# A routing block whose last gain, first gather and barriers move between VectorE and GpSimd

## The chip, the cores and the metric

One core of a Trainium2 chip runs the whole program. The metric is the device time of one execution in microseconds (us). The engines are named as in the profile: PE is TensorE (PEld its weight load), DVE is VectorE, ACT is ScalarE, POOL is GpSimd, SP is SyncE; the last one issues most of the DMAs, POOL those whose addresses come from a table (indirect DMAs).

## The reference

Two layers over 1,024 tokens of width 1,024, float32. Each layer does `x <- LN(alpha*x + mixer(x))` and then `x <- LN(alpha*x + MoE(x))`. The mixer of layer 0 is sliding-window attention beside a gated delta rule; that of layer 1 is a gated linear recurrence. The mixture routes each token to its best of 4 groups, and in that group to its best two of 8 experts (SwiGLU, inner width 512), so that 2,048 (token, choice) pairs go to 32 experts:

```python
def route(x):                         # x: 1024 tokens x 1024
    g = argmax(x @ rg + rg_b)         # 1 of 4 groups
    e = where(group(e) == g, x @ re + re_b, -inf)
    top2, id2 = top_k(e, 2)           # 2 of the 8 experts of the group
    return id2, softmax(g)[g] * softmax(top2)
for each expert e:                    # rows of e, in blocks of 128
    y = (silu(x_e @ gate_e) * (x_e @ up_e)) @ down_e
out = LN(alpha * x + sum over 2 choices of gate * y)
```

## The kernel before

The tokens stand in 8 row tiles of 128. In each layer four blocks of code follow each other; every block (`nc.Block()`) gives each engine a list of instructions of its own, and at its end all engines meet in a barrier.

**The mixer.** Not touched but for its barriers.

**`mix_and_route`**, the routing block. For each tile PE multiplies by the output projection; DVE adds the residual and takes the statistics of the LayerNorm (`normalise`, in two halves `hf`), ACT and DVE apply mean and root (for the last tile, `LAST` = 7, half each: ACT L1934, DVE L1807), DVE multiplies by the gain (`gain`, L1814), POOL adds the shift (`shift` on POOL, L1627), and SP stores the row to DRAM (`h_rows`). For the routing PE turns the tile (`turn`, L1669), ACT and DVE copy the turned halves out of PSUM (`evict`, L1940 and L1823), and PE computes the logits (L1680). The choice of experts is made in three batches of tiles, 0 to 3, 4 to 6 and 7: `choose(k)` and `count(k)` on DVE, `rank(k)` on PE (the place of each token within its expert), `place(k)` on DVE (two arrays with ones and token numbers) and `table(k)` on PE, which adds up from those arrays which token stands in which row of which block. The choice of batch 1 stands on DVE between the first and the second half of the last tile's `normalise`. After `table(2)` six small DVE instructions make of the table the source rows (`src_idx`) and the target rows (`dst_idx`). `idle` on PE (L1483) is a number of matrix products whose result nobody reads.

**`expert_blocks`.** 32 blocks of 128 rows and more where an expert has over 128. POOL gathers the rows of a block from DRAM (L2201), PE turns them (`turn_x`, L2239), and ACT splits them into a high part (`take_x`, L2313) and DVE into a low part (`rest_x`, L2363); the weights are split in the same way, piece by piece (ACT `take`, L2309; DVE `rest`, L2358). Each product is then three matrix products (L1488 to L1490). Before the first block DVE also computes with `over.offsets` and `over.firsts` (L2021, L2022) which expert the later blocks have.

**`combine`.** For each tile PE adds the two expert rows of each token, times their gates (L2472), DVE adds the residual (L2517) and the LayerNorm follows.

In what order an engine works is written out by hand. The last lines of PE's list in the routing block are

```python
rank(1)
idle(m, pe, 1, 2)
turn(LAST)
pe.wait_ge(summed, 2 * NT)
table(0)
logits(LAST)
```

## Time and profile before

| | us |
|---|---|
| median of 3 runs | 2235.71 |
| lowest and highest | 2234.79, 2238.24 |
| the profiled execution, its own time | 2233.29 |
| its span in the trace | 2231.4 |
| PE busy | 2108.3 |
| DVE busy | 1700.0 |
| ACT busy | 1399.2 |
| POOL busy | 501.6 |

The busy times belong to the profiled execution and add up what an engine did in the whole span; its mean granted TensorE clock was 0.974 of full speed. The profiled execution was 2.42 us faster than the median of the runs, and 1.89 us of its own time lie outside the span.

### The profile page before, as it was taken

What the parts mean: (1) busy time and instruction counts of PE and PEld (TensorE: products, weight loads), DVE (VectorE), ACT (ScalarE), POOL (GpSimd) and SP (SyncE); (2) the same over time, 40 slices, a digit from 0 to 9 for tenths busy, and PEclk for the clock granted to TensorE, in tenths of its full rate; (3) what the DMA queues carried; (4) which work ended last, traced back from release to release, by engine and by line L of the source; (5) the groups of instructions that cost most, each with busy time, mean ns of one, the idle gap of its engine ahead of it and who ended that gap; (6) DMA issues with size and microseconds to landing.
All of it is one profiled execution on the core that took longest, in us unless ns stands there. A gap on an engine that the chain in (4) does not pass through costs nothing. (4 is left out here: it accounts for less than half of the span.)

```text
span 2231.4 us, 30299 instructions
## 1 busy us (share of the span) xinstructions
PE 2108.3 (94%) x10819; PEld 1701.4 (76%) x10819; DVE 1700.0 (76%) x1797; ACT 1399.2 (63%) x1506; POOL 501.6 (22%) x325
## 2 busy tenths in 40 slices
PE   8999967899899999999997999999799999999996
PEld 7777856867588888888874877767588888888872
DVE  6466474564898999889875775564898889998886
ACT  4345354353478877888866248753478887778762
POOL 0000130011143333333320001101233333333323
PEclk9999989999899999999998999999899999999998
DMA  4222012050499999999954230060399999999966
GB/s 143 85 85 93 22 30 71 10 213 39 183 380 384 380 386 387 395 390 393 386 211 171 95 123 29 19 250 38 148 388 389 380 384 397 380 400 388 387 228 248
DMA packets 135343, 530.59 MB, mean 238 GB/s; under 512 B 37024, under 2 KB 41312, under 8 KB 101728
## 3 DMA queue, kind: packets, MB, share of 16 engines
q1 hardware_dynamic: 116256, 495.92, 58.4%
q0 software_dynamic: 19008, 33.60, 4.0%
q8 instruction: 51, 0.84, 0.2%
q14 instruction: 28, 0.23, 0.0%
HBM read 509.76 MB, written 51.95 MB: 252 GB/s over the span
## 5 line engine op out<-in xcount | busy, mean ns | idle before, releaser
L2358 DVE TENSOR_TENSOR w_lo_e<-raw,w_hi_e 128x2048 fp32r<-128x2048 f32 x192 | 439.1, 2292 | 53.7 <-ACT w_hi_e L2309 48.2
L2309 ACT ACTIVATE w_hi_e<-raw 128x2048 fp32r<-128x2048 f32 x192 | 367.4, 1917 | 124.3 <-PE ps L1490 99.5
L1488 PE MATMUL ps<-w_hi_e,x_hi_e 128*128 128x512 f32 x1024 | 406.1, 397 | 7.9 <-DVE x_lo_e L2363 5.6
L1490 PE MATMUL ps<-w_hi_e,x_lo_e 128*128 128x512 f32 x1024 | 399.8, 390 | 0.0
L1489 PE MATMUL ps<-w_lo_e,x_hi_e 128*128 128x512 f32 x1024 | 399.4, 390 | 0.0
L2358 DVE TENSOR_TENSOR w_lo_e<-raw_more_e,w_hi_e 128x2048 fp32r<-128x2048 f32 x128 | 292.8, 2287 | 47.2 <-ACT w_hi_e L2309 45.4
L2309 ACT ACTIVATE w_hi_e<-raw_more_e 128x2048 fp32r<-128x2048 f32 x128 | 245.7, 1920 | 18.1 <-PE ps L1490 15.4
L2213 POOL DMA_INDIRECT expert_rows<-hT,idx_e x64 | 97.4, 1522 | 668.5 <-ACT hT L2323 668.5
L1488 PEld LDWEIGHTS ps<-w_hi_e,x_hi_e 128*128 128x128 f32 x1024 | 192.8, 188 | 47.1 <-DVE x_lo_e L2363 5.9
L1490 PEld LDWEIGHTS ps<-w_hi_e,x_lo_e 128*128 128x128 f32 x1024 | 192.7, 188 | 41.3
L1489 PEld LDWEIGHTS ps<-w_lo_e,x_hi_e 128*128 128x128 f32 x1024 | 192.9, 188 | 37.9
L1488 PE MATMUL ps<-w_hi_e,hid_hi_e 128*128 128x512 f32 x512 | 199.4, 389 | 3.4 <-ACT hT L2323 3.4
L1490 PE MATMUL ps<-w_hi_e,hid_lo_e 128*128 128x512 f32 x512 | 199.2, 389 | 0.0
L1489 PE MATMUL ps<-w_lo_e,hid_hi_e 128*128 128x512 f32 x512 | 199.2, 389 | 0.0
L2309 ACT ACTIVATE w_hi_e<-hT 128x2048 fp32r<-128x2048 f32 x64 | 122.9, 1921 | 49.5 <-PE ps L1490 49.5
L2358 DVE TENSOR_TENSOR w_lo_e<-hT,w_hi_e 128x2048 fp32r<-128x2048 f32 x64 | 146.2, 2284 | 0.0
L1488 PEld LDWEIGHTS ps<-w_hi_e,hid_hi_e 128*128 128x128 f32 x512 | 96.1, 188 | 23.7 <-issue 3.8
L2209 POOL COPY idx_e<-dst_idx 128x1 int32 (+1 forms) x64 | 112.9, 1764 | 0.1
L1490 PEld LDWEIGHTS ps<-w_hi_e,hid_lo_e 128*128 128x128 f32 x512 | 96.1, 188 | 19.9
L1489 PEld LDWEIGHTS ps<-w_lo_e,hid_hi_e 128*128 128x128 f32 x512 | 96.1, 188 | 19.9
L1627 POOL TENSOR_TENSOR h<-h,ln_o 128x1024 f32<-128x1024 f32 x16 | 38.3, 2391 | 321.4 <-DVE h L1814 321.4
L2197 POOL COPY idx_e<-src_idx 128x1 int32 (+1 forms) x64 | 107.7, 1684 | 0.2 <-DMA hT<-h_rows,src_idx 0.2
(433 smaller groups left out, 4209.6 us busy)
## 6 DMA issues: line engine op xcount, KB each, us to landing
raw<-in_moe_w_up SPq DMA_DIRECT2D x126, 1024.0 KB, 7.9
raw_more_e<-in_moe_w_down SPq DMA_DIRECT2D x64, 1024.0 KB, 7.6
raw_more_e<-in_moe_w_gate SPq DMA_DIRECT2D x62, 1024.0 KB, 7.1
hT<-in_moe_w_gate SPq DMA_DIRECT2D x62, 1024.0 KB
raw<-in_moe_w_down SPq DMA_DIRECT2D x62, 1024.0 KB, 8.6
y_c_e<-expert_rows SPq DMA_DIRECT2D x32, 512.0 KB, 10.4
h_rows<-h SPq DMA_DIRECT2D x24, 512.0 KB, 2.7
w_ch<-in_w_ch SPq DMA_DIRECT2D x21, 512.0 KB, 3.5
```

What stands on the lines that cost most here:

```text
L1488: pe.matmul(out, lhs[0], rhs[0], start=start, stop=False)
L1489: pe.matmul(out, lhs[0], rhs[1], start=False, stop=False)
L1490: return pe.matmul(out, lhs[1], rhs[0], start=False, stop=stop)
L1627: pool.tensor_tensor(h[:, t, :], h[:, t, :], ln[:, 1, :], ALU.add).then_inc(ready, 1)
L2197: pool.tensor_copy(at, m.src_idx[:, bass.ds(b, 1)]).then_inc(idx_src, 1)
L2209: pool.tensor_copy(idx[:, j, 1:2], m.dst_idx[:, bass.ds(b, 1)]).then_inc(idx_dst, 1)
L2213: pool.indirect_dma_start(m.y_dram, bass.IndirectOffsetOnAxis(ap=idx[:, j, 1:2], axis=0), y[:, j, :], None, bounds_check=last_row, oob_is_ ...
L2309: act.activation(w_hi[:, p.split, :], ring[p.raw], ACT.Copy).then_inc(taken, 1)
L2358: v.tensor_tensor(w_lo[:, p.split, :], ring[p.raw], w_hi[:, p.split, :].bitcast(F32), ALU.subtract).then_inc(split, 1)
```

## The change

1. All seven blocks are opened with `no_gpsimd_drain=True`: the barrier at their end no longer drains POOL.
2. The gain of the last tile moves from DVE to POOL, ahead of POOL's shift.
3. POOL issues the first gather (block 0) at the end of the routing block, as soon as the last row is stored and `src_idx` is written (`sources`); the second stands first in the expert block.
4. The choice of batch 1 is split. Its first part stays ahead of the last half of `normalise`; the second choice and `count(1)` (`choose_of_rest(1, 1)`) come behind `normalise`, ahead of `evict(LAST)`. On PE `rank(1)` moves behind `table(0)`.
5. Batch 2 has one tile, and `choose_one` does it with fewer, fused instructions; `place` compares all tiles of a batch in one instruction; a third part in the arrays (the row within the 1,024 tokens) gives a second table, so that PE has twice the table products and DVE three instructions at the end in place of six.
6. In the expert block the split of the first rows of x comes earlier: ACT does `take` 0 and 1, `take_x`, `take` 2; DVE `rest` 0, `rest_x`, `rest` 1, and `over.firsts` later.
7. In `combine` the idle products ahead of the first tile are 10 and not 6 (20 records of the trace in place of 12).

The core of the diff:

```diff
-        with nc.Block() as block:
+        with nc.Block(no_gpsimd_drain=True) as block:
             @block.gpsimd
             def _(pool):
                 pool.wait_ge(s_ln, 32)
                 for t in range(NT):
+                    if t == LAST:
+                        pool.wait_ge(normed, t + 1)
+                        pool.wait_ge(high_normed, 1)
+                        pool.tensor_tensor(by_block(h[:, t, :]), xn[t], by_block(ln[:, 0, :]), ALU.mult).then_inc(gained, 1)
                     pool.wait_ge(gained, t + 1)
                     pool.tensor_tensor(h[:, t, :], h[:, t, :], ln[:, 1, :], ALU.add).then_inc(ready, 1)
+                last_token = pool.to_reg(SEQ - 1)
+                pool.wait_ge(stored, 16 * NT)
+                pool.wait_ge(sources, 1)
+                pool.indirect_dma_start(hT[:, 0, :], None, m.h_dram, bass.IndirectOffsetOnAxis(ap=m.src_idx[:, 0:1], axis=0),
+                                        bounds_check=last_token, oob_is_err=False).then_inc(gathered[0], 16)
...
-                            for part in range(2):
-                                mm = pe.matmul(ps[:, 0, 0:EXPERTS], slot[t][:, x, :], blk[t][:, x, part, :],
+                            for out, parts in enumerate(((2, 1), (0, 1))):
+                                for part in parts:
+                                    mm = pe.matmul(ps[:, out, 0:EXPERTS], slot[t][:, x, :], blk[t][:, x, part, :],
...
-                rank(1)
-                idle(m, pe, 1, 2)
+                idle(m, pe, 0, 2)
                 turn(LAST)
                 pe.wait_ge(summed, 2 * NT)
                 table(0)
+                rank(1)
                 logits(LAST)
...
                         if t == LAST and hf:
                             choose(1)
-                            count(1)
+                            choose_of_rest(1, 0)
...
                 normalise(LAST)
-                gain(LAST)
+                choose_of_rest(1, 1)
+                count(1)
                 evict(LAST)
                 place(1)
...
+                    for x in range(2):
+                        slots = m.hT_b[:, x, :].rearrange("p (t k w) -> p t k w", k=2, w=P)[:, at, 0, :]
+                        v.tensor_tensor(slots, cst[:, None, C_IOTA:C_IOTA + P].to_broadcast([P, n, P]),
+                                        route.rank[:, x, at, None].to_broadcast([P, n, P]), ALU.is_equal)
                     for t in range(at.start, at.stop):
                         for x in range(2):
-                            v.tensor_scalar(slot[t][:, x, :], cst[:, C_IOTA:C_IOTA + P], route.rank[:, x, t:t + 1], None, ALU.is_equal)
...
-                link(v.tensor_scalar(none, val, 0.0, float(NOBODY), ALU.is_equal, ALU.mult))
-                link(v.scalar_tensor_tensor(row, val, -1.0, none, ALU.add, ALU.add))
-                link(v.tensor_scalar(none, val, float(SEQ), -float(SEQ), ALU.is_gt, ALU.mult))
-                link(v.tensor_tensor(tab[:, 2, :], row, none, ALU.add))
-                v.tensor_copy(m.src_idx[:, 0:EXPERTS], tab[:, 2, :])
-                link(v.tensor_copy(m.dst_idx[:, 0:EXPERTS], row))
+                source, row, none = ps[:, 0, 0:EXPERTS], ps[:, 1, 0:EXPERTS], tab[:, 0, :]
+                link(v.tensor_scalar(none, source, 0.0, float(NOBODY), ALU.is_equal, ALU.mult))
+                v.scalar_tensor_tensor(m.src_idx[:, 0:EXPERTS], source, -1.0, none, ALU.add, ALU.add).then_inc(sources, 1)
+                link(v.scalar_tensor_tensor(m.dst_idx[:, 0:EXPERTS], row, -1.0, none, ALU.add, ALU.add))
...
-                for k in range(EARLY):
+                for k in range(2):
                     take(Piece(0, 0, k))
                 take_x(0, 0)
+                take(Piece(0, 0, 2))
...
                 over.offsets(v)
                 rest(Piece(0, 0, 0))
-                over.firsts(v)
+                rest_x(0, 0)
                 rest(Piece(0, 0, 1))
-                rest_x(0, 0)
...
-        idle(m, pe, 5, 6)
+        idle(m, pe, 5, 10)
```

DVE in the routing block of layer 0, before, from the last instruction of the first choice of batch 1 (L1856) to the eviction of the last tile (L1823); the last half of `normalise` begins at L1797:

```order
L1856 SCALAR_TENSOR_TENSOR lg_rt<-one_rt,lg_rt 128x3x32
L1850 TENSOR_REDUCE top_rt<-lg_rt 128x3
L1851 TENSOR_TENSOR score_o<-lg_rt,top_rt 128x96
L1852 TENSOR_TENSOR score_o<-score_o,cst 128x96
L1853 TENSOR_REDUCE down_rt<-score_o 128x3
L1854 TENSOR_TENSOR one_rt<-score_o,down_rt 128x96
...
L1866 TENSOR_TENSOR seen_before_o<-seen_rt,seen_before_o 128x32
L1797 SCALAR_TENSOR_TENSOR h<-h,ps 128x512
...
L1807 TENSOR_SCALAR y_hi_o<-h,stats_o 128x4x128
L1814 TENSOR_TENSOR h<-y_hi_o,ln_o 128x1024
L1823 TENSOR_SCALAR hT<-ps,ln_col_o 128x128 x4
```

The same place of the changed kernel, whose L1891, L1809, L1819 and L1833 are the L1856, L1797, L1807 and L1823 of before:

```order
L1891 SCALAR_TENSOR_TENSOR lg_rt<-one_rt,lg_rt 128x3x32
L1809 SCALAR_TENSOR_TENSOR h<-h,ps 128x512
...
L1819 TENSOR_SCALAR y_hi_o<-h,stats_o 128x4x128
L1885 TENSOR_REDUCE top_rt<-lg_rt 128x3
L1886 TENSOR_TENSOR score_o<-lg_rt,top_rt 128x96
L1887 TENSOR_TENSOR score_o<-score_o,cst 128x96
L1888 TENSOR_REDUCE down_rt<-score_o 128x3
L1889 TENSOR_TENSOR one_rt<-score_o,down_rt 128x96
L1893 TENSOR_TENSOR both_o<-one_rt 128x96
L1898 TENSOR_REDUCE seen_rt<-both_o 128x32
L1902 TENSOR_TENSOR seen_before_o<-seen_rt,seen_before_o 128x32
L1833 TENSOR_SCALAR hT<-ps,ln_col_o 128x128 x4
```

Eight instructions of the second choice moved from ahead of the last half of `normalise` to behind it, where they stand ahead of the eviction, and the gain is gone from this engine.

POOL in the changed kernel, from the shifts of the routing block (L1633) to the first copy of an index in the expert block (L2232); in the kernel before the row of eight shifts is followed by the two branches and then by both gathers:

```order
L1633 TENSOR_TENSOR h<-h,ln_o 128x1024 x7
L1631 TENSOR_TENSOR h<-y_hi_o,ln_o 128x1024
L1633 TENSOR_TENSOR h<-h,ln_o 128x1024
L1637 DMA hT<-h_rows,src_idx 128x1024
L1623 UNCONDITIONAL_BRANCH
L2224 UNCONDITIONAL_BRANCH
L2257 DMA hT<-h_rows,src_idx 128x1024
L2232 COPY idx_e<-src_idx 128x1
```

The gain of the last tile (L1631) stands ahead of the last shift, and the first gather (L1637) ahead of the branches that end the routing block.

DVE at the start of the expert block, changed kernel, from the last instruction of `over.offsets` (L2053) on; before, the order was `rest` 0, `firsts` (two rows), `rest` 1, `rest_x`, `rest` 2:

```order
L2053 TENSOR_TENSOR hT<-hT 128x32
L2394 TENSOR_TENSOR w_lo_e<-raw,w_hi_e 128x2048
L2399 TENSOR_TENSOR x_lo_e<-ps,x_hi_e 128x1024
L2394 TENSOR_TENSOR w_lo_e<-raw,w_hi_e 128x2048 x2
L2059 TENSOR_TENSOR hT<-one_rt,hT 128x512
L2060 TENSOR_REDUCE k_ov<-hT 128x16
```

The low part of the first rows (L2399) moved ahead of the second and third piece of weights, and `over.firsts` (L2059, L2060) behind the third.

## Rows read from the trace of the kernel before

**Rows 1.** Page, part 1: busy us, share of the span, instructions.

```profile
PE 2108.3 (94%) x10819; PEld 1701.4 (76%) x10819; DVE 1700.0 (76%) x1797; ACT 1399.2 (63%) x1506; POOL 501.6 (22%) x325
```

**Rows 2.** Timeline of DVE, layer 0, routing: start, us, instruction [idle before <-releaser].

```profile
567.62 0.68 DVE L1797 SCALAR_TENSOR_TENSOR h<-h,ps 128x512 f32<-128x512 f32 x1
...
570.94 1.23 DVE L1814 TENSOR_TENSOR h<-y_hi_o,ln_o 128x1024 f32<-128x1024 f32 x1 [0.30 <-ACT y_hi_o L1934]
572.11 1.37 DVE L1823 TENSOR_SCALAR hT<-ps,ln_col_o 128x128 f32<-128x128 f32 x4
...
576.64 0.20 DVE L1837 TENSOR_TENSOR lg_rt<-ps,rows 128x36 f32<-128x36 f32 x1 [0.19 <-PE ps L1680]
...
580.75 0.19 DVE L1857 TENSOR_TENSOR both_o<-one_rt 128x32 bf16<-128x32 f32 x1
...
584.17 0.18 DVE L1916 CAST src_idx<-tab_o 128x32 int32<-128x32 f32 x1
```

**Rows 3.** Timeline of PE, layer 0, routing and start of the experts.

```profile
565.11 0.40 PE L1490 MATMUL ps<-w_out_hi_o,hT_r 128*128 128x512 f32 x1
...
573.67 2.94 PE L1680 MATMUL ps<-w_route_o,hT 128*128 128x36 f32 x16 [1.21 <-ACT hT L1940]
...
590.29 1.16 PE L2239 MATMUL ps<-cst,hT 128*128 128x128 f32 x8 [0.74 <-DMA hT<-h_rows,src_idx]
594.09 0.50 PE L1488 MATMUL ps<-w_hi_e,x_hi_e 128*128 128x512 f32 x1 [2.64 <-DVE x_lo_e L2363]
```

**Rows 4.** Timeline of POOL, the same stretch.

```profile
572.24 2.34 POOL L1627 TENSOR_TENSOR h<-h,ln_o 128x1024 f32<-128x1024 f32 x1 [14.10 <-DVE h L1814]
585.85 1.21 POOL L2201 DMA_INDIRECT hT<-h_rows,src_idx  x1 [11.27 <-issue]
587.37 2.75 POOL L2201 DMA_INDIRECT hT<-h_rows,src_idx  x1 [0.30 <-issue]
```

**Rows 5.** Timeline of all engines, layer 0, while POOL shifts an earlier tile.

```profile
541.37 2.40 POOL L1627 TENSOR_TENSOR h<-h,ln_o 128x1024 f32<-128x1024 f32 x1 [11.35 <-DVE h L1814]
...
541.75 2.05 DVE L1841 TENSOR_TENSOR few_o<-lg_rt,gmax_rt 128x16 f32<-128x16 f32 x1
...
543.84 0.17 DVE L1842 TENSOR_TENSOR few_o<-few_o,cst 128x16 f32<-128x16 f32 x1
```

**Rows 6.** Timeline of PE, layer 1, the last tile's logits.

```profile
1582.32 3.63 PE L1680 MATMUL ps<-w_route_o,hT 128*128 128x36 f32 x16 [1.21 <-ACT hT L1940]
```

**Rows 7.** Windows: stretch, its us, each engine's busy us, PEclk, DMA share, GB/s.

```profile
574.50:588.00 13.50, 9.68 (x38) 5.26 (x38) 10.62 (x55) 3.05 (x2) 1.93 (x3) 0.50 0.12 43
```

**Rows 8.** Timeline of DVE, layer 0, start of the experts.

```profile
586.96 2.29 DVE L2358 TENSOR_TENSOR w_lo_e<-raw,w_hi_e 128x2048 fp32r<-128x2048 f32 x1 [0.20 <-ACT w_hi_e L2309]
...
592.82 1.22 DVE L2363 TENSOR_TENSOR x_lo_e<-ps,x_hi_e 128x1024 fp32r<-128x1024 f32 x1
...
605.22 2.29 DVE L2358 TENSOR_TENSOR w_lo_e<-raw_more_e,w_hi_e 128x2048 fp32r<-128x2048 f32 x1 [0.58 <-ACT w_hi_e L2309]
607.92 0.69 DVE L2369 TENSOR_TENSOR hT<-hT,ps 128x512 f32<-128x512 f32 x1 [0.41 <-PE ps L1490]
```

**Rows 9.** Timeline of PE, layer 0, second expert block's first products.

```profile
627.50 0.47 PE L1488 MATMUL ps<-w_hi_e,x_hi_e 128*128 128x512 f32 x1 [1.08 <-DVE w_lo_e L2358]
```

**Rows 10.** Timeline of PE, layers 0 and 1, start of `combine`.

```profile
1166.09 5.31 PE L1483 MATMUL ps<-cst 128*128 128x512 f32 x12
...
1175.14 7.08 PE L2472 MATMUL ps<-y_c_e,diag_c 128*128 128x512 f32 x12 [3.73 <-DMA y_c_e<-expert_rows]
...
2183.08 30.62 PE L2472 MATMUL ps<-y_c_e,diag_c 128*128 128x512 f32 x64 [3.71 <-DMA y_c_e<-expert_rows]
```

**Rows 11.** Timeline of DVE, layer 1, residuals of `combine`'s first tile.

```profile
2186.87 0.69 DVE L2517 SCALAR_TENSOR_TENSOR h<-h,ps 128x512 f32<-128x512 f32 x1 [15.44 <-PE ps L2472]
...
2189.70 0.69 DVE L2517 SCALAR_TENSOR_TENSOR h<-h,ps 128x512 f32<-128x512 f32 x1 [1.42 <-PE ps L2472]
```

**Rows 12.** Windows as above, layer 1, start of `combine`.

```profile
2183.00:2185.00 2.00, 1.92 (x3) 0.87 (x4) 0.00 (x0) 0.00 (x0) 0.00 (x0) 0.50 1.02 420
```

More of the change, by code:

```diff
@@ L172, in program @@
                 route = Route(m, layer, experts)
-                mix_and_route(m, layer, raw, landed, y, route, (w_first, w_first_r) if layer == 0 else None)
-                expert_blocks(m, layer, raw, landed, route, out if layer == 1 else None, w_ch[0])
+                gathered = [sem(f"gathered{layer}{j}") for j in range(2)]
+                mix_and_route(m, layer, raw, landed, y, route, gathered, (w_first, w_first_r) if layer == 0 else None)
+                expert_blocks(m, layer, raw, landed, route, gathered, out if layer == 1 else None, w_ch[0])
             end_stage()
@@ L578, in attention @@
         raw = lambda t: ps[:, 2 * (t % 2):2 * (t % 2) + 2, :].rearrange("p b (h w) -> p (b h) w", w=P)
-        with nc.Block() as block:
+        with nc.Block(no_gpsimd_drain=True) as block:
             @block.sync
@@ L770, in delta_keys @@
         span = lambda t: slice(t * P, (t + 1) * P)
-        with nc.Block() as block:
+        with nc.Block(no_gpsimd_drain=True) as block:
             @block.tensor
@@ L1015, in stages @@
             return ((2 * p, 2 * p + 1) if p < PAIRS else (), (2 * p - 2, 2 * p - 1) if p else ())
-        with nc.Block() as block:
+        with nc.Block(no_gpsimd_drain=True) as block:
             @block.sync
@@ L1272, in recurrent @@
         ROWS = {1: (0,), 2: (1,), 3: (2, 3), 4: (4,), 5: (5, 6), 6: (7,)}
-        with nc.Block() as block:
+        with nc.Block(no_gpsimd_drain=True) as block:
             @block.gpsimd
@@ L1619, in mix_and_route @@
         FIRST_ROWS = len(order) - 3
-        with nc.Block() as block:
+        with nc.Block(no_gpsimd_drain=True) as block:
             @block.gpsimd
@@ L1847, in choose, with choose_of_rest @@
                     link(v.tensor_tensor(groups, f[:, :, :, None].to_broadcast([P, n, GROUPS, PER_GROUP]), groups, ALU.add))
[L1848 to L1857 removed]
+                def choose_of_rest(k, x):
+                    at = BATCHES[k]
+                    n = at.stop - at.start
+                    wide = lambda x: x[:, :, None].to_broadcast([P, n, EXPERTS])
+                    e, sc, one = route.lg[:, at, GROUPS:], score[:, 0:n, :], route.one[:, x, at, :]
+                    link(v.tensor_reduce(route.top[:, x, at], e, AX, ALU.max))
+                    link(v.tensor_tensor(sc, e, wide(route.top[:, x, at]), ALU.is_ge))
+                    link(v.tensor_tensor(sc, sc, falling[:, None, :].to_broadcast([P, n, EXPERTS]), ALU.mult))
+                    link(v.tensor_reduce(route.down[:, x, at], sc, AX, ALU.max))
+                    link(v.tensor_tensor(one, sc, wide(route.down[:, x, at]), ALU.is_equal))
+                    if x == 0:
+                        link(v.scalar_tensor_tensor(e, one, -2e30, e, ALU.mult, ALU.add))
+                    else:
+                        v.tensor_tensor(both[:, at, :], route.one[:, 0, at, :], one, ALU.add).then_inc(chosen, 1)
                 def count(k):
@@ L2082, in gate, with expert_blocks @@
         link(v.tensor_tensor(gates[:, 1, :], gates[:, 0, :], vd[:, 0, :], ALU.mult))
-def expert_blocks(m, layer, raw, landed, route, out, w_next):
+def expert_blocks(m, layer, raw, landed, route, gathered, out, w_next):
     nc, a, sb, sem, ps, cst, hT = m.nc, m.a, m.sb, m.sem, m.ps, m.cst, m.hT
@@ L2117, in expert_blocks @@
         idx_src, idx_dst, go = sem(n_("idx_src")), sem(n_("idx_dst")), sem(n_("dma_may_go"))
-        gathered = [sem(n_(f"gathered{j}")) for j in range(2)]
         scattered = [sem(n_(f"scattered{j}")) for j in range(2)]
@@ L2153, in landings @@
                 return 16 * (12 // RAW * self.q + self.at // RAW + 1)
-        with nc.Block() as block:
+        with nc.Block(no_gpsimd_drain=True) as block:
             @block.sync
@@ L2191, in gather @@
                 def gather(b, j, before):
-                    if before is not None:
-                        pool.wait_ge(gathered[j], 16 * before)
-                    at = m.src_idx[:, b:b + 1] if before is None else idx[:, j, 0:1]
-                    if before is not None:
-                        pool.tensor_copy(at, m.src_idx[:, bass.ds(b, 1)]).then_inc(idx_src, 1)
-                        pool.wait_ge(idx_src, b - 1)
-                        pool.wait_ge(x_turned, b - 1)
+                    pool.wait_ge(gathered[j], 16 * before)
+                    at = idx[:, j, 0:1]
+                    pool.tensor_copy(at, m.src_idx[:, bass.ds(b, 1)]).then_inc(idx_src, 1)
+                    pool.wait_ge(idx_src, b - 1)
+                    pool.wait_ge(x_turned, b - 1)
                     pool.sem_inc(go, 1)
@@ L2220, in body @@
                         scatter(b - 2, j, None if isinstance(q, int) else q - 1)
[L2222 to L2223 removed]
+                pool.indirect_dma_start(x[:, 1, :], None, m.h_dram, bass.IndirectOffsetOnAxis(ap=m.src_idx[:, 1:2], axis=0),
+                                        bounds_check=last_token, oob_is_err=False).then_inc(gathered[1], 16)
                 r = every_block(pool, body)
@@ L2383, in body @@
                         if first(q, j) and k == 2:
+                            over.firsts(v)
                             over.places(v)
```

68 lines of the change are left out of this document (37 added, 31 removed).

## The prediction

> **What bounds the kernel now.** The page's first part says that PE is busy for 2108.3 of the 2231.4 us of the span, DVE for 1700.0 [rows 1]. Most of the change lies where PE is not the bound, so I looked for the holes in PE's row and read the timelines engine by engine there. There are two kinds of holes. One is the way from the last output projection to the first expert product, 565.51 to 594.09 in layer 0 [rows 3] and the same in layer 1; the other is the start of `combine`, where PE waits 3.7 us for the rows of the experts in either layer [rows 10].
>
> The first way is one chain, in which nothing else covers what an instruction takes. The reader is to follow it through [rows 2 to 4]: the last projection ends at 565.51; DVE is still at the choice of batch 1 and takes the last half of `normalise` up at 567.62; the gain follows at 570.94, the eviction at 572.11, the logits at 573.67, the choice of batch 2 from 576.64 to 580.94, and the source rows are there at 584.35. The first gather goes out on POOL at 585.85, its rows are turned at 590.29, and the first product waits for their low part until 594.09.
>
> After that the ramp of the first two blocks is DVE's. Its work goes from `rest` 0 by `rest_x`, with stops of 0.58 and 0.41 us [rows 8], to the piece for which PE still waits 1.08 us at 627.50 [rows 9]. From there PE sets the pace, so a delay up to that point stays until the end.
>
> **The choice of batch 1 and the gain.** Eight instructions leave the place ahead of L1797, which then starts as soon as the projection ends: 565.55 in place of 567.62, 2.07 us earlier. `normalise` takes what it took: DVE was done 0.30 us before the gain [rows 2], so 3.02 us after L1797 began, and both halves were normed 0.30 us later. Now the gain starts on POOL and the second choice on DVE at nearly the same time.
>
> The trace has that meeting. POOL's shift ran from 541.37 for 2.40 us; DVE's L1841, with both inputs in SBUF, began at 541.75 and took 2.05 us, to the end of the shift, where its like L1842 took 0.17 [rows 5]. The eviction, whose input is in PSUM, kept its 1.37 us under a shift of 2.34 [rows 2, 4]. The choice has four instructions like L1841 left once its first two have slipped in (times the falling row, equality, sum, `seen_before`). A gain has no row on POOL; I take the 2.40 of a shift, which has the same size and also two inputs; not below DVE's 1.23, and not above 4.8. So gain and shift fill POOL from 3.4 to 8.3 us behind L1797, with one DVE instruction between them, and the last three or four of the choice, about 0.27 us each, end at 9.13. Then the eviction: 4.49 us behind L1797 before, 9.13 now, 4.64 later. With the earlier start and 1.37 for the eviction the logits begin at 565.55 + 9.13 + 1.37 + 0.05 = 576.10, **2.43 us later** than 573.67; in layer 1 the same steps give 2.41. `rank(1)` needs the same choice and stands ahead of the logits on PE, so it cannot run ahead of it either. If nothing blocks, the eight end 5.25 us behind L1797 and the logits come 1.45 us earlier: that is the other bound.
>
> A rule of the Trainium skill bears on this (page SBUF — State Buffer, section "SBUF: two separate sides"): GpSimd and VectorE share a pair of ports as an exclusive lock, and a VectorE instruction with two SBUF inputs and a GpSimd instruction that reads SBUF keep each other out for the whole of the one that started first. This speaks against the change and the row agrees (2.05 us for 0.17); by the rule all four instructions are blocked, which gives the +2.43, while without it one could hold L1841 for a single accident and would have the −1.45.
>
> **The logits.** In layer 0 the 16 products took 2.94 us, in layer 1 3.63 [rows 3, 6]. The granted clock was 0.50 from 574.5 to 588.0 [rows 7], so only the start of layer 0's logits had the faster clock; 2.43 us later they lie wholly in the slow stretch: **+0.7 us** in layer 0 (0 to 0.7), nothing in layer 1.
>
> **Batch 2 and the tables.** The choice goes from 20 instructions to 16. From L1837 to L1857 there are 19 steps in 4.11 us [rows 2], 0.22 us each, so 0.87 less at most; the fused ones read three operands and have no row, so I take −0.6. The six instructions for the slots of batch 1 become two; they are hidden behind the logits, for which DVE waited 0.19 [rows 2]. The last table has 8 products for 4: +0.15. The end has three instructions for six: −0.66. Together **−1.1 us** a layer (−1.5 to −0.7).
>
> **Barriers and gathers.** Between `src_idx` (584.35) and the first gather lie 1.50 us, of barrier and of the start of the issue. POOL stood idle for 11.27 us ahead of it [rows 4], so a drain had nothing to drain, and the barriers without it cost the same; for the seven I take 0 (±1 in all). The gather now goes out about 0.85 us sooner against the start of the expert block. But POOL has an issue of 1.21 us [rows 4] to pass before it meets the others, who all wait for it: between 0 (its sequencer passes on at once) and 1.6 (it comes after the end of the issue, with what precedes it). I take **+0.25**.
>
> **The start of the expert block.** DVE goes from `rest` 0, which ends 4.3 us behind the block's start, to `rest_x`. It then needs the gather, PE's turning (1.16) and ACT's copy. Even with the earlier gather this is there 6.7 us behind the start, so DVE stands for some 2.5 us, where it used to do `firsts` and `rest` 1 (2.29). PE's first product comes 1.1 us sooner, but the pieces behind it come later. Of the 2.5 us about 1.0 is given back at DVE's two later stops, 0.58 and 0.41. So I take **+1.4 us** in layer 0 and +1.6 in layer 1 for the end of the ramp, between −1.1 (the first product decides) and +2.5 (nothing is given back).
>
> **`combine`.** 12 idle products take 5.31 us [rows 10], 0.44 each; 20 take 8.85 and end at 1174.94, just before the first rows come at 1175.14. They delay nothing. The 3.7 us of standing still ahead of the mixing are gone. With them as it was, the clock was at 0.50 [rows 12] and layer 1's first two halves were done at 2186.87 and 2189.70 [rows 11]. At the mean of all 64 (30.62 / 64 = 0.48 us) the eight products of a tile take 3.8 us, to 2186.9: **−2.8 us**; DVE, which waited 1.42 us there, goes on without a wait. In layer 0 the first 12 took 7.08 where 12 times 0.48 is 5.7: **−1.4**. Together −4.2 (0 if the clock falls all the same).
>
> **The sum.** Layer 0: 2.43 + 0.7 − 1.1 + 0.25 + 1.4 = +3.7. Layer 1: 2.41 − 1.1 + 0.25 + 1.6 = +3.2. `combine`: −4.2. In all +2.6 us. The profiled execution took 2233.29, so it would be 2235.9; the median of the runs is 2.42 above it, 2235.71 + 2.6 = **2238.3 us**, 0.1% slower, which a measurement cannot tell from no change: I count 0.2%, 4.5 us, as the bound of what it can, so faster begins below 2231.2 and slower above 2240.2.
>
> **The rivals.**
> - The choice is not held up, and the routing gets shorter. For it: only L1841 and its like in layer 1 are seen to wait, with 16 columns; against it: they wait to the very end of the shift. Each layer is then 1.45 us earlier in place of 2.4 later, without the cold logits: −0.9 and −0.7, with `combine` −5.8 and 2229.9 us. Faster.
> - The barrier waits for the issue of the first gather. For it: issues on POOL are seen with 1.21 and 2.75 us, and everyone waits for POOL; against it: the second gather's row begins 0.31 us behind the first's end, which tells nothing of the barrier. 1.35 more in each layer: 2241.0. Slower, and it decides above 0.95 us in each layer.
> - The clock of `combine` falls all the same: the idle products bring nothing, 2242.5. For it: PE had 0.50 in a stretch in which it was busy for 9.68 of 13.5 us [rows 7]; against it: the 3.7 us of standing are gone. Slower.
> - DVE does not bound the ramp, since what it does late there is not needed for the next piece: −1.1 in place of +1.4 and −1.0 in place of +1.6, 2233.2. For it: PE had no wait between 594.09 and 627.50; against it: DVE's stops add up to 1 us, less than the 2.5. The same.
>
> **How the numbers follow.** My forecast 0.39, the choice not held 0.2, the barrier 0.16, the clock 0.1, the ramp 0.15. The forecast's own terms (0.4 for the fused instructions, 0.7 for the clock, ±1 for barriers and ramp) make it 2236 to 2241. The range takes in the first rival's 2229.9 and the third's 2242.5 with a little behind each: 2229.0 to 2243.5. Faster by over 0.2%: nearly all of the first rival, and a share of the last where two of its gains come together, 0.23. Slower: the clock, most of the barrier, and 0.04 of the forecast's upper end, 0.27. The same: 0.5.
>
> **What would show it.** In the profile after: L1887 and L1889 (or their neighbours) with over 2 us each where POOL does L1631 and L1633, and the eviction L1833 some 9 us behind L1809; logits at about 3.6 us; a DVE wait of over 2 us ahead of the first L2399, and the wait for a later piece of weights grown to over 2 us at the second block; `combine`'s first products at a clock near 1. It is wrong if the instructions of the second choice keep their 0.26 us under POOL's gain, if POOL comes late to the barrier, or if the mixing of the first tile still takes 6.6 us.

## The result

The changed kernel takes 2239.69 us (median of 17 runs, 2234.48 to 2243.09), the kernel before 2234.21 us (17 runs beside it). The ratio is 1.0024 with a 95% interval of 1.0017 to 1.0030, so the change costs some 5.4 us. That lies inside the range, 1.4 us above the forecast; against the kernel before the forecast had said 2.6 us more.

Its profiled execution took 2236.58 us (span 2234.8), 3.1 us less than the median. This is the timeline of DVE in the routing block of layer 0, from the last half of `normalise` (L1809) to the source rows (L1954); columns as in [rows 2]:

```profile
563.28 0.69 DVE L1809 SCALAR_TENSOR_TENSOR h<-h,ps 128x512 f32<-128x512 f32 x1
...
566.78 2.32 DVE L1887 TENSOR_TENSOR score_o<-score_o,cst 128x96 f32<-128x96 f32 x1
569.14 0.25 DVE L1888 TENSOR_REDUCE down_rt<-score_o 128x3 f32<-128x96 f32 x1
569.43 2.10 DVE L1889 TENSOR_TENSOR one_rt<-score_o,down_rt 128x96 f32<-128x96 f32 x1
571.56 0.26 DVE L1893 TENSOR_TENSOR both_o<-one_rt 128x96 bf16<-128x96 f32 x1
...
572.25 1.36 DVE L1833 TENSOR_SCALAR hT<-ps,ln_col_o 128x128 f32<-128x128 f32 x4
...
577.35 0.20 DVE L1866 TENSOR_TENSOR lg_rt<-ps,rows 128x36 f32<-128x36 f32 x1 [1.01 <-PE ps L1691]
...
580.95 0.19 DVE L1857 TENSOR_TENSOR both_o<-one_rt 128x32 bf16<-128x32 f32 x1
...
583.80 0.19 DVE L1954 SCALAR_TENSOR_TENSOR src_idx<-ps,tab_o 128x32 int32<-128x32 f32 x1
```

POOL in the same stretch, with the first rows of the expert block:

```profile
566.64 2.35 POOL L1631 TENSOR_TENSOR h<-y_hi_o,ln_o 128x1024 f32<-128x1024 f32 x1 [10.76 <-ACT y_hi_o L1972]
569.07 2.34 POOL L1633 TENSOR_TENSOR h<-h,ln_o 128x1024 f32<-128x1024 f32 x1
584.88 1.21 POOL L1637 DMA_INDIRECT hT<-h_rows,src_idx  x1 [13.47 <-POOLq L1623]
586.40 0.99 POOL L2257 DMA_INDIRECT hT<-h_rows,src_idx  x1 [0.31 <-issue]
589.36 0.18 POOL L2232 COPY idx_e<-src_idx 128x1 int32<-128x1 int32 x1 [1.98 <-DMA hT<-h_rows,src_idx]
```

The two rows of 2.32 and 2.10 us on DVE end 0.1 us behind gain and shift on POOL (568.99 and 571.41); the reduction between them, with one input, keeps its 0.25. On PE, and on DVE for the first rows of x:

```profile
562.78 0.39 PE L1491 MATMUL ps<-w_out_hi_o,hT_r 128*128 128x512 f32 x1
...
573.71 3.60 PE L1691 MATMUL ps<-w_route_o,hT 128*128 128x36 f32 x16 [1.45 <-issue]
...
584.89 0.61 PE L2022 MATMUL ps<-seen_rt,cst 128*128 128x32 f32 x2 [1.36 <-PEq L1623]
585.32 5.02 PE L1484 MATMUL ps<-cst 128*128 128x512 f32 x6
590.17 1.05 PE L2274 MATMUL ps<-cst,hT 128*128 128x128 f32 x8
593.60 0.50 PE L1489 MATMUL ps<-w_hi_e,x_hi_e 128*128 128x512 f32 x1 [2.37 <-DVE x_lo_e L2399]
...
609.94 0.50 PE L1489 MATMUL ps<-w_hi_e,x_hi_e 128*128 128x512 f32 x1 [2.46 <-DVE w_lo_e L2394]
629.83 0.47 PE L1489 MATMUL ps<-w_hi_e,x_hi_e 128*128 128x512 f32 x1 [0.36 <-DVE w_lo_e L2394]
```

```profile
592.32 1.23 DVE L2399 TENSOR_TENSOR x_lo_e<-ps,x_hi_e 128x1024 fp32r<-128x1024 f32 x1 [3.14 <-ACT x_hi_e L2348]
...
620.27 2.29 DVE L2394 TENSOR_TENSOR w_lo_e<-raw_more_e,w_hi_e 128x2048 fp32r<-128x2048 f32 x1 [0.47 <-ACT w_hi_e L2344]
```

And `combine`, PE in both layers, then DVE in layer 1, which answer to [rows 10] and [rows 11]:

```profile
1167.80 8.74 PE L1484 MATMUL ps<-cst 128*128 128x512 f32 x20
1176.83 10.85 PE L2508 MATMUL ps<-y_c_e,diag_c 128*128 128x512 f32 x24 [0.28 <-DMA y_c_e<-expert_rows]
...
2187.57 4.00 PE L2508 MATMUL ps<-y_c_e,diag_c 128*128 128x512 f32 x8 [0.29 <-DMA y_c_e<-expert_rows]
2192.79 24.64 PE L2508 MATMUL ps<-y_c_e,diag_c 128*128 128x512 f32 x56 [1.22 <-DMA y_c_e<-expert_rows]
```

```profile
2189.89 0.69 DVE L2553 SCALAR_TENSOR_TENSOR h<-h,ps 128x512 f32<-128x512 f32 x1 [13.96 <-PE ps L2508]
...
2191.61 0.69 DVE L2553 SCALAR_TENSOR_TENSOR h<-h,ps 128x512 f32<-128x512 f32 x1 [0.30 <-PE ps L2508]
```

A stand or stop of an engine is its idle time ahead of an instruction, the first number in a row's brackets. Cut at the same instructions, the two profiled executions differ as follows. "Ramp" is from the first instruction of the expert block to the wait with which PE begins the third block of rows (629.83). The row of [rows 9], 627.50, is that place as well, although its heading says second; PE's second block begins at 609.94 here.

| stretch | before, us | after, us | difference | forecast |
|---|---|---|---|---|
| start to the last projection, layer 0 | 565.11 | 562.78 | −2.33 | 0 |
| last projection to expert block, layer 0 | 19.84 | 22.10 | +2.26 | +2.28 |
| ramp, layer 0 | 42.55 | 44.95 | +2.40 | +1.4 |
| other expert blocks, layer 0 | 538.59 | 537.97 | −0.62 | 0 |
| `combine`, layer 0 (first mixing to next layer) | 46.75 | 45.35 | −1.40 | −1.4 |
| mixer, layer 1 | 351.86 | 351.91 | +0.05 | 0 |
| last projection to expert block, layer 1 | 20.54 | 22.08 | +1.54 | +1.56 |
| ramp, layer 1 | 41.17 | 44.39 | +3.22 | +1.6 |
| other expert blocks, layer 1 | 538.60 | 537.97 | −0.63 | 0 |
| `combine`, layer 1 (to the end) | 48.32 | 47.23 | −1.09 | −2.8 |

The first row is taken for no effect of the change. PE's first instruction of the routing block stands at 453.43 before and 451.75 after, and in the profiles of the experiments between 451.27 and 456.59, whatever they change; that is 1.68 of the 2.33 us. The other 0.65 lie in the routing block, and the same part of layer 1, in the row of its mixer, shows nothing (+0.05). Without the first row the differences add up to 5.7 us, near the 5.4 of the ratio.

### The profile page after: what moved, and what is told of

Read it like the earlier page. It is cut to its first block and busy times, and to the rows that moved or that the text cites. A ratio compares the mean times of both kernels' runs of the same rounds, so it can differ in the third digit from the quotient of the medians.

```text
span 2234.8 us, 30454 instructions
## 1 busy us (share of the span) xinstructions
PE 2109.8 (94%) x10899; PEld 1705.2 (76%) x10899; DVE 1703.2 (76%) x1761; ACT 1398.6 (63%) x1506; POOL 504.9 (23%) x327
## 5 line engine op out<-in xcount | busy, mean ns | idle before, releaser
L2232 POOL COPY idx_e<-src_idx 128x1 int32 (+1 forms) x64 | 110.0, 1718 | 3.8 <-DMA hT<-h_rows,src_idx 3.7
L1633 POOL TENSOR_TENSOR h<-h,ln_o 128x1024 f32<-128x1024 f32 x16 | 38.2, 2388 | 293.1 <-DVE h L1824 293.0
```

The lines of the kernel that those rows point to most:

```text
L1633: pool.tensor_tensor(h[:, t, :], h[:, t, :], ln[:, 1, :], ALU.add).then_inc(ready, 1)
L2232: pool.tensor_copy(at, m.src_idx[:, bass.ds(b, 1)]).then_inc(idx_src, 1)
```

## The experiments

Times are medians, each with its ratio to the kernel before, run beside it, and the 95% interval. "Start of the experts" is measured from PE's first idle product behind the last projection; in the changed kernel it is 21.9 us in both layers.

**The second choice ahead of the last half again.**

```diff
                             choose_of_rest(1, 0)
+                            choose_of_rest(1, 1)
+                            count(1)
...
                 normalise(LAST)
-                choose_of_rest(1, 1)
-                count(1)
                 evict(LAST)
```

> The changed kernel with the second choice of batch 1 and its count ahead of the last half of normalise again; the last gain stays on POOL. If POOL's gain and shift keep VectorE's instructions with two SBUF inputs out, L1887 and L1889 of the changed kernel (2.32 and 2.10 us) go back to 0.26, and the eviction follows normalise without the 4.5 us between. The last half begins 2.1 us later, the logits come 2.4 us sooner after the last projection; but the slots of batch 1 (two SBUF inputs as well) now fall under the shift and are stopped for 1 to 2 us, so that the choice of batch 2 starts 1.7 us sooner in each layer: 2239.7 - 3.4 = 2236.3 us. If the shift does not touch the slots: 2.4 to 3.1 in each layer, 2234.3. Rival: the eight instructions cost their 2.1 us wherever they stand and the delay is in the order of PE's list (rank ahead of the logits): no change, 2239 to 2240.

Measured: 2235.66 us, 1.0004 (0.9996 to 1.0013). The experts start 19.8 and 19.7 us behind the last projection, 2.1 sooner in each layer. That is 0.4 more than expected; in this profile the logits took 2.07 and 1.98 us, where the changed kernel has 3.60, which this run does not separate from the edit. The instructions of the choice are back at 0.26. In DVE's and POOL's timelines the slots (the comparisons with which `place` fills the first of its arrays) are seen in their place:

```profile
573.92 1.80 DVE L1918 TENSOR_TENSOR hT_b<-cst,rank_rt 128x384 bf16<-128x384 f32 x2
```

```profile
572.48 2.35 POOL L1633 TENSOR_TENSOR h<-h,ln_o 128x1024 f32<-128x1024 f32 x1
```

1.80 us in place of 1.03 for the two, until the shift ends at 574.83 and a little longer. So the wait moves to whichever instruction with two SBUF inputs stands under POOL, smaller here because only part of the shift covers the slots.

**The gain back on VectorE, the choice still behind.**

```diff
-                    if t == LAST:
-                        pool.wait_ge(normed, t + 1)
-                        pool.wait_ge(high_normed, 1)
-                        pool.tensor_tensor(by_block(h[:, t, :]), xn[t], by_block(ln[:, 0, :]), ALU.mult).then_inc(gained, 1)
...
                 normalise(LAST)
+                gain(LAST)
                 choose_of_rest(1, 1)
```

> The changed kernel with the last gain on VectorE again, the second choice still behind it. Theory of the shared lock: the shift alone (2.34 us, from about 4.6 to 7.0 us behind the start of the last half) still stops one of the choice's instructions for its whole length, and the gain's 1.23 us stand ahead of it, so the eviction begins 8.7 us behind the last half in place of 9.0: time 2239.1 us, the same as the changed kernel within 1 us. Rival (GpSimd is only slow with the gain, 2.35 us for 1.23, and the choice itself is not held up): the eviction begins 6.8 us behind the last half, 2.2 sooner in each layer, 2235.3 us.

Measured: 2239.14 us, 1.0020 (1.0011 to 1.0029), the eviction 8.7 us behind the last half (563.79 to 572.47). One instruction of the choice, not two, has the length of the shift; DVE and POOL:

```profile
568.53 2.34 DVE L1884 TENSOR_TENSOR score_o<-lg_rt,top_rt 128x96 f32<-128x96 f32 x1
```

```profile
568.42 2.34 POOL L1629 TENSOR_TENSOR h<-h,ln_o 128x1024 f32<-128x1024 f32 x1 [12.02 <-DVE h L1822]
```

The rival, by which the choice itself is not held up, falls: the experts start at 21.6 and 21.5, 0.3 sooner. Where the gain runs matters little as long as the choice lies under the shift.

**POOL behind the choice.**

```diff
                         pool.wait_ge(high_normed, 1)
+                        pool.wait_ge(counted, 2)
                         pool.tensor_tensor(by_block(h[:, t, :]), xn[t], by_block(ln[:, 0, :]), ALU.mult).then_inc(gained, 1)
```

> The changed kernel, in which POOL waits with the last gain until the count of batch 1 is done. If the lock is the cause, all instructions of the second choice take 0.26 us, the eviction begins 5.3 us behind the last half (9.0 in the changed kernel) and the logits 6.7 (10.4); gain and shift then lie on the slots and the arrays of batch 1 and stop those, until about 12 us behind the last half, so that the choice of batch 2 starts 1.9 us sooner in each layer: 2236 us. Rival (no lock, the choice is late for another reason): the choice keeps its 2 us instructions or the eviction stays at 9.0, and the time at 2239.7.

Measured: 2235.20 us, 1.0000 (0.9991 to 1.0009). Here nothing is taken from DVE and one wait is added on POOL, and the kernel gains 4.5 us; the experts start at 19.4 us in both layers. The instruction that took 2.32 us is back at 0.26, the eviction stands 5.1 us behind the last half (564.79 to 569.86), and the slots now pay; DVE, then POOL:

```profile
568.29 0.26 DVE L1888 TENSOR_TENSOR score_o<-score_o,cst 128x96 f32<-128x96 f32 x1
...
569.86 1.36 DVE L1834 TENSOR_SCALAR hT<-ps,ln_col_o 128x128 f32<-128x128 f32 x4
...
571.90 3.59 DVE L1917 TENSOR_TENSOR hT_b<-cst,rank_rt 128x384 bf16<-128x384 f32 x2
```

```profile
570.11 2.35 POOL L1632 TENSOR_TENSOR h<-y_hi_o,ln_o 128x1024 f32<-128x1024 f32 x1 [12.73 <-DVE seen_before_o L1903]
572.54 2.53 POOL L1634 TENSOR_TENSOR h<-h,ln_o 128x1024 f32<-128x1024 f32 x1
```

The slots end at 575.49 with POOL's shift at 575.07; the eviction, out of PSUM, keeps 1.36 under the gain.

**The old order at the start of the expert block.**

```diff
-                for k in range(2):
+                for k in range(EARLY):
                     take(Piece(0, 0, k))
                 take_x(0, 0)
-                take(Piece(0, 0, 2))
...
                         if first(q, j) and k == 2:
-                            over.firsts(v)
                             over.places(v)
...
                 rest(Piece(0, 0, 0))
-                rest_x(0, 0)
+                over.firsts(v)
                 rest(Piece(0, 0, 1))
+                rest_x(0, 0)
```

> The changed kernel with the old order at the start of the expert block (ScalarE: three pieces, then the rows; VectorE: first piece, firsts, second piece, rows). If the new order is the loss there, VectorE no longer stands 2.7 to 3.1 us for the high part of the rows, PE's wait of 2.46 us for a piece of weights near 609.9 and 620.7 falls to about 1, and from the start of the expert block to the end of the last block it takes 581.1 us in layer 0 and 579.8 in layer 1, as before, for 582.9 and 582.4: 4.4 us less, 2235.3 us. Rival: the first products come 0.4 us sooner by the new order and the longer ramp has its cause in the transfers; then the old order brings nothing or costs 0.8: 2239.7 to 2240.5.

Measured: 2232.05 us, 0.9993 (0.9984 to 1.0001): 0.31% below the changed kernel, some 7 us and not 4.4. The direction is the theory's, the size is larger. DVE has no stand ahead of the rows, and behind its first product PE has one wait, that of [rows 9]:

```profile
593.78 1.22 DVE L2398 TENSOR_TENSOR x_lo_e<-ps,x_hi_e 128x1024 fp32r<-128x1024 f32 x1
```

```profile
595.05 0.50 PE L1489 MATMUL ps<-w_hi_e,x_hi_e 128*128 128x512 f32 x1 [2.84 <-DVE x_lo_e L2398]
627.07 0.47 PE L1489 MATMUL ps<-w_hi_e,x_hi_e 128*128 128x512 f32 x1 [1.28 <-DVE w_lo_e L2393]
```

The ramp takes 41.2 us in layer 0 (585.90 to 627.07) and 41.1 in layer 1, where the changed kernel has 44.95 and 44.39. I had set it against the 42.55 of before in layer 0, where PE's first products took 0.58 to 0.63 us and not 0.39; so the order costs 3.8 and 3.2 us.

**`firsts` sooner, the rest of the new order kept.**

```diff
                         if first(q, j) and k == 2:
-                            over.firsts(v)
                             over.places(v)
...
                 rest(Piece(0, 0, 0))
+                over.firsts(v)
                 rest_x(0, 0)
```

> The changed kernel with firsts ahead of the first rows' low part again; ScalarE's order and the rows ahead of the second piece stay new. Theory: what the ramp loses is the time for which VectorE stands, since VectorE bounds it; firsts (1.4 us) now lie in that stand, which falls from 3.1 and 2.7 us to 1.7 and 1.3, so 1.4 us are won in each layer: 2239.7 - 2.8 = 2236.9 us. Rival: the loss is that firsts and places come late for the table that PE needs (0.42 us wait at L2029) and for the weights behind it, in an amount that has nothing to do with the stand; then the whole loss of 3.2 to 3.8 us a layer goes, 2232.7, or nothing, 2239.7.

Measured: 2235.89 us, 1.0008 (1.0000 to 1.0017). DVE's stand falls to 1.63 us in layer 0 and 1.44 in layer 1, and the ramp to 43.3 (588.05 to 631.35) and 43.1: 1.6 and 1.3 less, the 1.4 us of `firsts`. So the ramp loses the stand of the engine that bounds it, near enough in full. The rest of what it has over the old order (43.3 for 41.2) is a second stop of DVE, 0.46 us at 621.78, like that of 0.47 at 620.27 in the changed kernel.

```profile
595.29 1.23 DVE L2399 TENSOR_TENSOR x_lo_e<-ps,x_hi_e 128x1024 fp32r<-128x1024 f32 x1 [1.63 <-ACT x_hi_e L2348]
```

**Four idle products ahead of the first turning.** The only edit is in PE's list of the expert block:

```diff
-                idle(m, pe, 7, 3)
+                idle(m, pe, 7, 2)
```

> The changed kernel with four idle products in place of six ahead of the turning of the first rows. Theory: the rows of the early gather are there about 4.5 us behind the start of the expert block, but PE turns them only at 5.3, after its idle products; with four it turns them at 4.5, VectorE stands 0.8 us less, and 0.8 us are won in each layer, 2238.1 us, unless the clock falls in the ramp. Rival: the rows themselves are late (PE then waits for the gather), nothing changes: 2239.7; or the clock of the turning and the first products falls to half, 2241.

Measured: 2240.36 us, 1.0027 (1.0017 to 1.0038), no gain. Half of the theory holds: the rows are turned 4.6 us behind the start of the block (584.52), not 5.3. But then PE waits for them, turns them in 1.39 us and not 1.05, and its next products take 0.57 to 0.63; DVE stands 2.79 us in place of 3.14, and the ramp is 0.3 us shorter in each layer, not 0.8.

```profile
584.94 3.76 PE L1484 MATMUL ps<-cst 128*128 128x512 f32 x4
589.13 1.39 PE L2274 MATMUL ps<-cst,hT 128*128 128x128 f32 x8 [0.42 <-DMA hT<-h_rows,src_idx]
592.89 0.57 PE L1489 MATMUL ps<-w_hi_e,x_hi_e 128*128 128x512 f32 x1 [2.37 <-DVE x_lo_e L2399]
```

**Ten idle products in the kernel before.**

```diff
-        idle(m, pe, 5, 6)
+        idle(m, pe, 5, 10)
```

> The kernel before with ten idle products ahead of combine in place of six, nothing else. Theory: the first tile is mixed at the full clock, 1.4 us are won in layer 0; in layer 1 2.6 us are won in the first tile and about 1.1 given back, because the second tile's rows are not there yet: -2.5 us, 2231.9. Rival: the rows of the second tile bound both layers, or the won time is lost in the longer wait for the last rows: no change, 2234.

Measured: 2233.56 us, 1.0001 (0.9992 to 1.0010). Layer 0 wins its 1.4 us (45.35 from the first mixing to the next layer). Layer 1 loses: 49.56 us from the first mixing to the end, 48.32 before. Its rows of PE and of DVE, and the windows of the stretch (columns as in [rows 7]):

```profile
2182.94 3.99 PE L2472 MATMUL ps<-y_c_e,diag_c 128*128 128x512 f32 x8 [0.29 <-DMA y_c_e<-expert_rows]
2189.10 25.89 PE L2472 MATMUL ps<-y_c_e,diag_c 128*128 128x512 f32 x56 [2.17 <-DMA y_c_e<-expert_rows]
```

```profile
2192.71 0.69 DVE L2517 SCALAR_TENSOR_TENSOR h<-h,ps 128x512 f32<-128x512 f32 x1 [3.31 <-PE ps L2472]
```

```profile
2187.00:2189.00 2.00, 0.00 (x0) 0.00 (x0) 1.57 (x4) 0.29 (x1) 0.00 (x0) 0.99 1.02 416
2189.00:2191.00 2.00, 1.90 (x3) 0.85 (x4) 0.37 (x2) 1.24 (x1) 0.00 (x0) 0.50 1.03 420
```

The second tile's rows come 6.2 us behind the first's. PE is done with the first tile by then, stands 2.17 us, and begins the second at a granted clock of 0.50. Of the ten profiles with ten idle products and no more, layer 1's `combine` takes 47.2 to 47.5 us in four, in which the second tile's mixing begins 5.2 to 5.5 us behind the first's, and 49.6 to 49.8 in six, in which it begins 5.9 to 6.4 behind; with six idle products it takes 48.2 or 48.3 in all three.

**The barriers alone.** The kernel before, with all seven blocks opened as `nc.Block(no_gpsimd_drain=True)`.

> The kernel before with the seven blocks opened without GpSimd's drain, nothing else. Theory: POOL stands idle ahead of the barriers, the drain costs nothing: 2234.4, no change within 1 us, and 0.5 us from VectorE's last instruction of the routing block to the first of the expert block as before. Rival: each barrier becomes 0.3 us shorter, as the time from 24 us to the routing block in the changed kernel (0.67 us less) could mean: 2232 to 2233.

Measured: 2234.42 us, 0.9997 (0.9988 to 1.0006). The barrier ahead of the expert block became no shorter: from the end of `dst_idx` (587.51 and 1596.92) to DVE's first instruction of the expert block it takes 1.02 and 0.62 us, where it was 0.53 and 0.54. The other barriers were not read one by one; the time shows no gain from all of them together, within some 2 us.

```profile
588.53 0.19 DVE L2005 TENSOR_TENSOR g_ov<-lg_rt,gmax_rt 128x32 f32<-128x32 f32 x1 [1.02 <-PEq L1621]
...
1597.54 0.19 DVE L2005 TENSOR_TENSOR g_ov<-lg_rt,gmax_rt 128x32 f32<-128x32 f32 x1 [0.61 <-PEq L1621]
```

**Choice, gain and ramp as before, the rest of the change kept.** The three edits shown above together (choice back, gain back, old order).

> The changed kernel with three things as they were: the second choice ahead of the last half, the gain on VectorE, the old order at the start of the expert block. The remaining parts (fused choice of the last tile, two tables, first gather early, barriers without the drain, ten idle products) should then show what they bring. By the theory (the lock and the ramp are the only losses) each layer wins 0.8 us up to the expert block and combine 2.5 us in all against the kernel before: about 2230 us, 0.2% faster; counted from the changed kernel 2239.7 - 7.0 (ramp) - 5.3 (choice and gain) = 2227.4. Rival: something else in the change costs as well (twice as many table products, POOL's late arrival at the barrier), then 2232 or more.

Measured: 2228.09 us, 0.9975 (0.9966 to 0.9984): 5.6 us faster than the kernel before and 11 faster than the changed one. The experts start 19.0 and 19.1 us behind the last projection. In the three versions below it is 19.1 to 20.3: the logits took 2.0 to 2.1 us where it is 19.0 or 19.1, and 3.63 in the others. So one profile does not settle a difference of 1 us in this number.

**The same with the first gather in the expert block.**

```diff
                 pool.wait_ge(stored, 16 * NT)
-                pool.wait_ge(sources, 1)
-                pool.indirect_dma_start(hT[:, 0, :], ...).then_inc(gathered[0], 16)
...
-                pool.indirect_dma_start(x[:, 1, :], ...).then_inc(gathered[1], 16)
+                for j in range(2):
+                    pool.indirect_dma_start(x[:, j, :], ...).then_inc(gathered[j], 16)
```

> As the kernel before in this list, with the first gather in the expert block again. If the barrier waits for POOL's start of the issue, the expert block begins 0.3 us sooner after the last table instruction (0.5 us in place of 0.8); the rows come 0.85 us later, which costs nothing as long as PE's idle products end later than they do: 0.6 us less in the two layers, within the noise of the time, so the trace decides. Rival: the early gather brings the first rows sooner to the first product; then the first product comes 0.5 to 0.9 us later in each layer without it, and the time is 1 to 2 us longer.

Measured: 2228.98 us, 0.9980 (0.9971 to 0.9989), which the time cannot tell from the version above. The barrier takes 0.59 and 0.61 us, 0.81 and 0.73 with the early gather. The early gather has one thing for it: the second one is issued from 585.67 on, half of it before VectorE begins its first subtraction of weights at 586.17, and takes 1.00 us. Without the early gather that issue begins under the subtraction and takes 2.80 us.

**The same three back, and six idle products ahead of `combine`.** The edit of the idle products above, undone.

> The version with choice, gain and ramp as before (2228.1 us), and six idle products ahead of combine in place of ten. Theory: 1.4 us are lost in layer 0; in layer 1 it depends on when the second tile's rows come: 1.1 us lost where they come 5.3 us behind the first's, up to 1.2 won where they come 6.2 behind, since PE then stood 2.2 us and mixed the second tile at half the clock. 2228.1 + 1.4 + 0.3 = 2229.8 us. Rival: with the idle products worth nothing on the whole, as their run alone showed (2233.56 against 2233.75), 2228.

Measured: 2230.58 us, 0.9983 (0.9975 to 0.9992). Against the 0.9975 of the version with ten that is 1.8 us more, as the theory has it (1.7), but the intervals overlap, so the time does not exclude the rival. The trace has 48.19 us in layer 1 where the profile with ten had 47.24.

**The same three back, with a pause covered.**

```diff
             mix(t)
+            if t == 0 and last:
+                idle(m, pe, 5, 2)
```

> The version with choice, gain and ramp as before, and four idle products of 0.44 us more between the mixing of the first and the second tile in layer 1. Theory: they cover PE's stand, so the second tile is mixed at the full clock also where its rows come late; where they come after 5.3 us it is mixed 0.5 us later than without. Residual of the second tile 2.3 us behind the start of its mixing (3.6 where the clock had fallen). In the time 0.0 to 0.7 us less, 2227.4 to 2228.1. Rival: it is not the stand of 2.2 us that makes the second tile slow; then its first residual comes 3.6 us behind the start again where the rows are late.

Measured: 2229.05 us, 0.9977 (0.9968 to 0.9986), no difference that shows in the time. In this profile the rows were late (6.2 us), and the second tile was mixed fast all the same, its first residual 2.4 us behind the start, not 3.6; `combine` took 48.22 us. PE and DVE:

```profile
2184.21 1.88 PE L1484 MATMUL ps<-cst 128*128 128x512 f32 x4
2186.56 24.64 PE L2506 MATMUL ps<-y_c_e,diag_c 128*128 128x512 f32 x56 [0.47 <-DMA y_c_e<-expert_rows]
```

```profile
2188.92 0.69 DVE L2553 SCALAR_TENSOR_TENSOR h<-h,ps 128x512 f32<-128x512 f32 x1 [2.08 <-PE ps L2506]
```

## Why the prediction was right, and where its sizes were off

**The choice of batch 1 and the gain: right in mechanism and size.** The eviction stands 8.97 us behind the last half (forecast 9.13), and the logits begin 2.4 us later after the last projection in layer 0 (10.93 for 8.56 us, forecast 2.43). The three experiments on it show the cause from three sides: without the choice under POOL, with half of POOL's work under it, and with POOL held back. The rule of the Trainium skill that was weighed (page SBUF — State Buffer, section "SBUF: two separate sides") is borne out by these traces: DVE instructions with two SBUF inputs waited to the end of a POOL instruction (2.32, 2.10, 2.34 us for 0.26), and under a POOL instruction a reduction (0.25) and, with POOL held back, the eviction out of PSUM (1.36) did not.

**Logits, batch 2, tables, barrier: right.** The logits took 3.60 us (+0.66, forecast +0.7). From the first instruction on batch 2 to `both` there are 3.60 us where [rows 2] have 4.11 (−0.5, forecast −0.6). The barrier grew from 0.53 to 0.80 us in layer 0 and from 0.54 to 0.72 in layer 1, of which 0.2 and 0.1 go with the early gather and POOL's later arrival; it does not wait for the end of the issue, which began as the expert block did. That rival falls. The sum up to the expert block was +2.28 and +1.56 and came out as +2.26 and +1.54.

**The start of the expert block: the mechanism was right, the size too small.** The term was +1.4 and +1.6 and measured +2.4 and +3.2, or +3.8 and +3.2 against the ramp with the old order in the otherwise same kernel. DVE has the same work in both orders, so the difference is in its stops. Three sizes were off:

- The stand was 3.14 and 2.65 us for 2.5, in layer 0 because the early rows, there at 589.36, were turned only behind PE's six idle products. So the gather's 0.85 us, which I had counted, was hidden by the idle products, and one cannot simply cut these, as the run with four showed.
- "About 1.0 is given back at DVE's two later stops" held in layer 0, where both are gone (0.58 and 0.41), and had nothing behind it in layer 1: the kernel before has no such stop there. The two go with slow first products. Of the 16 ramps with the old order that the profiles hold, eight have products of some 0.6 us near the start and these two stops, and take 42.4 to 43.8 us; the other eight, layer 1 of the kernel before among them, have neither and take 41.1 to 41.6 us.
- A new stop stood in no term: 0.47 us at 620.27 and 0.39 in layer 1, behind ACT, which had itself waited for PE (0.82 us at 617.35 in layer 0).

Stand and new stop make 3.6 and 3.0 of the 3.8 and 3.2 us. The sign that was named, a wait of over 2 us for a piece of weights, came at the second block (609.94), 20 us before the wait of [rows 9], which fell from 1.08 to 0.36.

**`combine`: right in layer 0, too large in layer 1.** The term was −2.8 and in the profile −1.1, and over the ten profiles −0.8 to −1.1 in four and +1.2 to +1.5 in six. The first tile was indeed mixed at the full clock (its second residual 4.0 us behind the start, 6.6 before); that DVE "goes on without a wait" was wrong (1.11 us ahead of the second tile's first residual in this profile). A faster first tile meets the arrival of the second tile's rows, which the slow one had covered. That the clock falls all the same, the third rival, came true in six of the ten profiles, one tile later than I had put it; with the stand filled by idle products (2.17 us to 0.47) the second tile was mixed fast though its rows came as late.

**Barriers: right.** 0 was forecast, and without the drain alone the time is the same (0.9997).

Together the ramps are 2.6 us above their terms and layer 1's `combine` 1.7; the expert blocks' 1.25 us go the other way: 2.6 + 2.6 + 1.7 − 1.25 = 5.7, and 5.4 was measured, just beyond the bound of 0.2% where I had put the larger chance inside it. That 5.7 meets 5.4 so closely is partly luck: it compares one execution with one, layer 1's `combine` is one of the four good ones there, and the kernel before had the slow ramp in layer 0. Each of the two differs by 1.4 us or more between executions. The sign of the sum was right because the lock was priced from one row of a shift and a small instruction, not from its 0.17 us.

## What to carry to other kernels

Moving an instruction from VectorE to GpSimd does not free VectorE while what follows there has two SBUF inputs (below is one that was held with a single one): look for a row in which the two met, and count what is left of the GpSimd instruction for each one that it meets; put under it only work out of PSUM or reductions, which kept their time here. Where an engine bounds a stretch, moving a wait ahead of its ready work costs the whole wait, less the stops that it had behind it, even if the first product comes sooner; read such stops in each layer, since they can belong to one execution. When one tile is made faster, ask next when the second tile's data come, and take the price from more than one execution if that arrival scatters.

## What the runs showed of the hardware that was not expected

- One input from SBUF was no safeguard. In the kernel before, an instruction of `combine` with one tensor input, SBUF to SBUF, fell under POOL's shift in layer 1. It took 2.35 us, where its like in `normalise` (L1807, at 570.09) took 0.55:

```profile
2222.24 2.35 DVE L2509 TENSOR_SCALAR h<-h,stats_c 128x512 f32<-128x512 f32 x1
```

```profile
2221.96 2.34 POOL L2438 TENSOR_TENSOR h<-h,ln_c_e 128x1024 f32<-128x1024 f32 x1 [1.94 <-DVE h L2505]
```

- The granted clock in `combine` was 0.50 after a stand of 2.17 us (ten idle products in the kernel before) and stayed at 1.00 after one of 1.27 (choice, gain and ramp as before), so that a difference of 0.9 us in an arrival becomes 2.3 us at the end (49.56 and 47.24 us).
- The barrier ahead of the expert block was not shorter without GpSimd's drain: 0.6 to 1.0 us in place of 0.5.
- An expert block takes 17.67 us in the changed kernel and its variants and 17.69 before, 0.62 us in a layer (537.97 for 538.59 us); what it comes from was not tried.
- The stage ahead of the routing block varied by 5.3 us between executions (451.27 to 456.59 us), more than most edits here are worth, so that cutting two profiles at the same instructions told more than their spans.
